# Order of the high and low matmuls inside a projection unit: alternating, or two high then two low

**Profiler page.** How to read it: one execution, slowest core, us unless ns; L and a number is a source line. 1 busy time by engine, 2 the same in 40 slices (tenths; PEclk the granted TensorE clock), 3 DMA queues, 4 the chain that set the end, 5 groups by cost and what they waited for, 6 DMA issues and landing times.

```text
span 2237.3 us, 36865 instructions
## 1 busy us (share of the span) xinstructions
PE 2206.4 (99%) x12644; PEld 1920.6 (86%) x12644; DVE 1529.2 (68%) x2299; ACT 1033.9 (46%) x1465; POOL 29.5 (1%) x32
## 2 busy tenths in 40 slices
PE   7999999999999999999999999999999999999997
PEld 5888888888888888888888888888888888888886
DVE  7777667765665665677777777777656656756665
ACT  4544445443443443445455444554434434434453
POOL 3000000000000000000000000000000000000000
PEclk9999999999999999999999999999999999999998
DMA  8444446555555555555544444455555555555552
GB/s 283 170 169 169 166 159 220 188 188 188 182 189 183 179 188 187 187 187 188 176 162 171 168 169 169 170 188 183 187 182 182 186 187 187 187 187 184 183 188 84
DMA packets 64439, 405.65 MB, mean 181 GB/s; under 512 B 6615, under 2 KB 15831, under 8 KB 16380
## 3 DMA queue, kind: packets, MB, share of 16 engines
q1 hardware_dynamic: 61838, 401.71, 50.1%
q10 hardware_dynamic: 2174, 2.17, 0.3%
q0 software_dynamic: 368, 0.99, 0.1%
HBM read 402.70 MB, written 2.14 MB: 181 GB/s over the span
## 4 chain that ended last, share of the span: by engine, by line
issue 78%; PE 20%; DVE 1%; DMA 0%; ACT 0%; POOL 0%; DVEq 0%; SPq 0%; POOLq 0%; ACTq 0%
PE acc L956 12%; PE acc L960 6%; PE ps_o L1006 0%; PE ps_scores L1006 0%; DMA x<-xT_dram 0%; DVE gx L604 0%; PE ps_aux L1074 0%; PE ps_attn_t L1038 0%; ACT gx L336 0%; DVE w_lo L543 0%; PE ps_scores L1061 0%; DVE bias L210 0%; POOL rstd_col L283 0%; PE ps_v L1027 0%; DVEq L81 0%
## 5 line engine op out<-in xcount | busy, mean ns | idle before, releaser
L956 PE MATMUL acc<-gx,w_hi 128*128 128x512 f32 x3440 | 1211.6, 400 | 8.9 <-DVE gx L604 8.3
L543 DVE TENSOR_TENSOR w_lo<-raw,w_hi 128x1024 fp32r<-128x1024 f32 x752 | 916.4, 1223 | 329.6 <-ACT w_hi L310 314.9
L310 ACT ACTIVATE w_hi<-raw 128x1024 fp32r<-128x1024 f32 x752 | 795.2, 1058 | 633.2 <-PE acc L960 342.9
L960 PE MATMUL acc<-gx,w_lo 128*128 128x256 f32 x3440 | 932.1, 281 | 0.0
L956 PE MATMUL acc<-mid,w_hi 128*128 128x512 f32 x2560 | 894.4, 399 | 0.4 <-DVE mid L894 0.4
L956 PEld LDWEIGHTS acc<-gx,w_hi 128*128 128x128 f32 x3440 | 635.3, 188 | 147.2 <-DVE gx L604 6.9
L960 PE MATMUL acc<-mid,w_lo 128*128 128x256 f32 x2560 | 693.0, 281 | 0.0
L960 PEld LDWEIGHTS acc<-gx,w_lo 128*128 128x128 f32 x3440 | 651.5, 189 | 20.1
L956 PEld LDWEIGHTS acc<-mid,w_hi 128*128 128x128 f32 x2560 | 470.8, 188 | 104.2 <-DVE mid L894 0.7
L960 PEld LDWEIGHTS acc<-mid,w_lo 128*128 128x128 f32 x2560 | 483.3, 189 | 16.1
L317 ACT ACTIVATE copied<-acc 128x256 f32<-128x256 f32 x215 | 82.1, 382 | 361.0 <-PE acc L956 356.7
(11 more groups left out here) (100 smaller groups left out, 524.5 us busy)
## 6 DMA issues: line engine op xcount, KB each, us to landing
raw<-weights_dram SPq DMA_DIRECT2D x375, 1024.0 KB, 4.8
x<-xT_dram SPq DMA_DIRECT2D x4, 512.0 KB, 9.0
bias<-bias_line SPq DMA_DIRECT2D x2, 1024.0 KB, 7.1
bias<-bias_line ACTq DMA_DIRECT2D x2, 1024.0 KB, 10.4
raw<-weights_dram SPq DMA_DIRECT2D x2, 512.0 KB, 6.1
bias<-bias_line SPq DMA_DIRECT2D x2, 512.0 KB, 7.2
out_dram<-bias SPq DMA_DIRECT2D x2, 512.0 KB, 3.8
out_dram<-bias SPq DMA_DIRECT2D x2, 384.0 KB, 3.2
```

The source lines that it names most:

```text
L310: act.activation(w_hi[:, n % RING, :], raw[:, u % RAW_SLOTS, part * HALF:(part + 1) * HALF], ACT.Copy).then_inc(hi_ready, 1)
L543: dve.tensor_tensor(w_lo[:, n % RING, :], raw[:, u % RAW_SLOTS, part * HALF:(part + 1) * HALF], w_hi[:, n % RING, :].bitcast(F32), ALU.sub ...
L956: return pe.matmul(acc_of(u)[:], w_hi[:, n % RING, cols], operand[:, kt, :], start=kt == 0, stop=kt == KT - 1)
L960: return pe.matmul(acc_of(u)[:, SEQ:], w_lo[:, n % RING, cols], operand[:, kt, 0:SEQ], start=False, stop=False)
```

**Timings so far.**

| what | before |
|---|---|
| median of three runs | 2239.19 us |
| profiled execution, span | 2237.3 us |
| PE (matmul) busy | 2206.4 us, 99% |
| PEld (weight load) busy | 1920.6 us, 86% |
| DVE busy | 1529.2 us, 68% |
| ACT busy | 1033.9 us, 46% |
| high matmuls on `gx`, one | 3440, 400 ns |
| low matmuls on `gx`, one | 3440, 281 ns |
| mean DMA rate | 181 GB/s |

**Reference program.**

```python
def sqrelu_mlp(h, w1, w2):
    return jnp.square(jax.nn.relu(h @ w1)) @ w2

def reference(x, ...):
    for i in range(DEPTH):                       # DEPTH = 2
        h = rmsnorm(x, norm_mix_g[i])
        if i % 2 == 0:
            x = x + even_mixer(h, w_in_even[j], w_fnet[j], w_out_even[j], rel_bias_table)
        else:
            x = x + diff_attention(h, w_qkv_odd[j], w_out_odd[j], ...)
        x = x + sqrelu_mlp(rmsnorm(x, norm_ffn_g[i]), w_ff1[i], w_ff2[i])
    return rmsnorm(x, norm_final_g)
```

**Patch.** In each half, the high matmul of every k-tile is issued at its turn, and after every second one the low matmuls of both k-tiles follow. The order of a half becomes high, high, low, low, four times. The swap at the unit's last k-tile is gone: a unit ends with a low matmul, which carries the `stop` flag, and the high matmuls carry none.

```diff
                     cols = slice(j * P, (j + 1) * P)
-
-                    def hi():
-                        return pe.matmul(acc_of(u)[:], w_hi[:, n % RING, cols], operand[:, kt, :], start=kt == 0,
-                                         stop=kt == KT - 1)
-
-                    def lo():
-                        return pe.matmul(acc_of(u)[:, SEQ:], w_lo[:, n % RING, cols], operand[:, kt, 0:SEQ],
-                                         start=False, stop=False)
-
-                    if kt == KT - 1:
-                        lo()
-                        ins = hi()
-                    else:
-                        hi()
-                        ins = lo()
+                    pe.matmul(acc_of(u)[:], w_hi[:, n % RING, cols], operand[:, kt, :], start=kt == 0, stop=False)
+                    if j % 2:
+                        for i in (j - 1, j):
+                            ins = pe.matmul(acc_of(u)[:, SEQ:], w_lo[:, n % RING, i * P:(i + 1) * P],
+                                            operand[:, kts[i], 0:SEQ], start=False, stop=kts[i] == KT - 1)
                 ins.then_inc(w_used, 1)
```

**Forecast.** TensorE's matmul start-to-start distance was taken as the bound (376 units, 2125 us of 2239). Exchanged neighbours cost the same 0.35 us and late tiles under 1 us, so 2238.5 us was predicted, range 2229 to 2248.

**After the run.** Faster: a run takes 1.1% less time than it did.

The changed kernel takes 2214.85 us (median of four runs, 2214.36 to 2215.82) against 2238.74 us before in the same comparison. The ratio is 0.9894 with a 95% interval of 0.9882 to 0.9905: 24 us or 1.1% faster. The forecast was 2238.5 us and no change.

What follows compares the result with a forecast made beforehand.

Steps and rivals of the forecast that it cites:

- What bounds the kernel: TensorE almost everywhere: the distance between matmul starts counts, 353 ns per high and low together, 2125 us of the 2239.
- Nothing is added or removed, no engine gets other work: The change adds and removes no matmul, weight load or column; it only exchanges neighbours.
- the ends of halves brought no new waits: ScalarE and VectorE get signals at the same ends of halves as before; waits on them remain absent.
- term of under 1 us for late operand tiles: At units with late operand tiles, three matmuls rather than two follow the last wait: 0.12 us each, under 1 us in all.
- the exchange of neighbours, priced at zero: In each unit, seven more low-low and high-high neighbours replace unlike steps, at the same cost to within a few ns.
- 2 to 3 ns of rounding on 2632 exchanges: Allowance on 7 x 376 exchanges: 2 ns each makes 5 us; low after low 3 ns dearer makes 8 us, 2247 us.
- 0.35 for 0.35 us: At unit ends, low-low 0.12 plus high-high 0.23 us equals the unlike steps' 0.24 plus 0.11 us.
- The mirrored case in the forecast: High after high cheaper by 3 ns at the exchanges, giving 2231 us; chance of any faster result 0.19.

**Why the prediction was wrong, and what it had right.**

**The main cause.** The gain is in the pace of TensorE's matmuls itself, which depends on the order of the wide and narrow ones. In the MLP stages of the kernel before, the alternation (strict but for the swap at each unit's end) had settled into a repeating pattern of three pairs, 353.3 ns for one high and one low matmul. The order high, high, low, low runs in a pattern of four pairs at 348.3 ns: 5.0 ns less on each of 4096 pairs is 20.5 us, and the MLP stages did fall by 20.4 us of the kernel's 24. That the order was bad for the pattern it fell into, and not for alternation as such, is shown by one kernel in which each MLP stage keeps the old order for three units, has the swap of its fourth unit at the third k-tile in place of the last, and then alternates strictly with no swap: from that swap on it ran in a fast pattern of 346.7 ns a pair to the end of both stages, and it took 2212.6 us, less than the change's 2214.9.

**What bounds the kernel: right.** TensorE is busy 99% in both profiles, waits are short, and the start-to-start distance is what counts. The stages outside the MLP moved by 3.3 us together.

**Nothing is added or removed, no engine gets other work: right.** The instruction count is 36865 in both, DVE and ACT are busy as long as before within 1 us, and the ends of halves brought no new waits. The forecast's term of under 1 us for late operand tiles can't be told from noise: the waits on them came to 9.1 us against 8.3, but to 8.9 and 9.4 us in two kernels that alternate as before.

**The step that failed: the exchange of neighbours, priced at zero.** The prediction took the steps at a unit's end (low to low 0.12 us, high to high 0.23) as what each such neighbour costs anywhere, found that they sum to the same 0.35 us as a high-to-low and a low-to-high, and allowed 2 to 3 ns of rounding on 2632 exchanges (the 2 ns make 5 us, though the range of 2229 to 2248 is nearly twice as wide on either side). The change saved 24 us, 9 ns an exchange, and ended 14 us below the range.

The price isn't a property of the neighbours. These are means over the MLP and output projection matmuls, those that read `mid`, from the trace's records, in ns. A step is the distance from the start of one matmul to the start of the next:

| step | before | after | four high, then four low |
|---|---|---|---|
| high, then low | 236.1 | 233.3 | 228.4 |
| low, then high | 116.9 | 115.9 | 118.4 |
| high, then high | 235.8 | 232.9 | 233.6 |
| low, then low | 119.9 | 114.6 | 118.6 |

All four steps fell with the change, also the two whose neighbours it only made rarer. The samples at unit ends were taken inside the slow pattern, at one fixed place of it, and told nothing of another order. By the prices of before, the new order would have cost (236.1 + 116.9 + 235.8 + 119.9) / 2 = 354.4 ns a pair, even more than 353.0; it costs 348.3. In the prediction's own sum, an exchange at these prices costs 2.7 ns more (355.7 against 353.0), 7 us on 2632 of them. So the rounding wasn't the fault: the same method with exact steps would have forecast a slower kernel, and its 0.35 for 0.35 us only hid that.

What the timeline's 10 ns did hide was the warning. One row can't show that the old steps came in a cycle of six lengths, 113 to 120 and 233 to 241 ns, and so that the steps at a unit's end were samples from one place of a cycle. Nor can it show a change of 5 ns on a pair of 353 (1.4%). The mean over many pairs, or the count in a window of 500 us (2833 against 2873 matmuls), shows that at once.

**The mirrored case in the forecast** had high after high cheaper by 3 ns and came to 2231 us. Its direction was that of the result, its mechanism not. High after high did fall by 2.9 ns, but so did high before low, by 2.8. A fixed saving on like neighbours would have made groups of four high and four low better still, about 2203 us by the change's gain; they took 2227.8 us.

**Rivals that fell.** It isn't that neighbours read the same operand tile: with the order high, low, low, high, in which each k-tile's two matmuls stay side by side, the kernel took 2214.3 us with the very steps of the change, and with the low matmul one k-tile late it took 2236.3 us although no two neighbours shared a tile. Taking away the swap alone, with the `stop` flag moved as in the change, left 2238.8 us; one of its ten runs took 2225.0 us, for which no trace is there. Moving the low matmul's output to the accumulator's other columns left 2238.6 us and the slow pattern.

**What stays open.** Which part of TensorE makes the steps unequal isn't shown. The granted clock there is full (1.00, the 2.4 GHz level) in both patterns, so it isn't the clock. A candidate, only argued, is the load of the next weights. In the records it starts 2 to 5 ns behind the start of a matmul and so has only the 112 to 120 ns of a low step until the next load starts, when it lies under one. Its record is longer than that, 188 ns on average. The page of the kernel before has this row of high weight loads (count, then us busy and mean ns of one):

```profile
L956 PEld LDWEIGHTS acc<-gx,w_hi 128*128 128x128 f32 x3440 | 635.3, 188 | 147.2 <-DVE gx L604 6.9
```

The Trainium skill, TensorE: Matmul & The Clock Gate, section "LDWEIGHTS (loading the stationary operand)", gives such a load the number of columns over 1.2 in ns, an estimate of 107 ns for 128 columns; the records have 188. No run here took the loads apart. The same page's section "Back-to-back issue gap" puts an isolated warm matmul at its columns over 2.4 plus 2.5 ns, an estimate of 325 ns for this pair; the traces measured 346.7 in the fast pattern, 348.3 in the change's and 353.3 in the slow one, and the measurement decides.

**What to carry to other kernels.**

Where TensorE streams without waits, compare orders of wide and narrow matmuls by the mean over hundreds of them, not by single rows: a repeating order may lock into a slow or a fast rhythm, and here that was worth 1.1%. Don't price a reordering by the steps of the few like neighbours in the old order. An order that comes back to the same rhythm can be the safer choice than one with two rhythms, even if the better of these is faster: high, high, low, low ran at 348.3 ns in both MLP stages of both kernels with that order of kinds, one trace of each, while alternation ran at 346.7 or 353.3 ns, as a hook or one swap happened to leave it.

**What the runs showed that was not expected.**

- One kind of instruction stream, strict alternation of 512 and 256 columns, ran at two paces at the same granted clock (1.00) and with the same work on the other engines: 353.3 and 346.7 ns a pair, 1.9% apart. Each lasted for nearly the whole of stages of over 700 us.
- The place of a single swap decided which: behind a low step of 117 or 118 ns it led from the slow pattern to the fast one, and with no swap after it that pattern stayed, 2212.6 us in all. In the kernel before, from the third unit of an MLP stage on, the swap at the unit's end fell behind the slow pattern's step of 120 ns and left it slow.
- Fewer changes of kind weren't better. Two high and two low in turn gave 348.3 ns for one high with one low, four and four 350.8, and strict alternation 353.3 or 346.7.
